# Four sums of activation quarters per token half, made by GpSimd in place of VectorE

**Trace summary.** The page is one execution under the profiler, slowest core; times in us unless marked ns, Lnnn a source line. Parts: engine busy times, 40 slices in busy tenths (PEclk is TensorE's granted clock), DMA queues, the critical chain, the costliest instruction groups (busy, mean ns, idle before and its releaser), DMA issues. The chain is left out here.

```text
span 3702.4 us, 44992 instructions
## 1 busy us (share of the span) xinstructions
PE 3255.8 (88%) x15808; PEld 2615.5 (71%) x15808; DVE 2537.4 (69%) x4800; ACT 1831.9 (49%) x3051; POOL 371.0 (10%) x587
## 2 busy tenths in 40 slices
PE   3797888799797799878789989979989999999999
PEld 3675666677685577665567768768868887888877
DVE  5542588887793667776766557777788875565676
ACT  2310478787773788778866653332232222322233
POOL 0010011110100100000000000011212120000141
PEclk7898989899897799989989999989999999999999
DMA  6354333322335432111101124644454445664565
GB/s 206 102 194 142 101 93 104 96 85 71 100 106 161 143 103 76 46 46 32 45 28 36 35 96 159 205 163 149 154 178 150 149 152 206 227 227 159 192 213 208
DMA packets 334618, 475.95 MB, mean 129 GB/s; under 512 B 29057, under 2 KB 218705, under 8 KB 333985
## 3 DMA queue, kind: packets, MB, share of 16 engines
q1 hardware_dynamic: 285936, 308.29, 26.6%
q0 software_dynamic: 48464, 164.88, 12.6%
HBM read 316.07 MB, written 156.98 MB: 128 GB/s over the span
## 5 line engine op out<-in xcount | busy, mean ns | idle before, releaser
L2066 PE MATMUL m_ps<-m_h,w_hi 128*128 128x512 f32 x1792 | 560.7, 394 | 42.5 <-DVE m_h L1704 21.0
L2066 PEld LDWEIGHTS m_ps<-m_h,w_hi 128*128 128x128 f32 x1792 | 340.6, 191 | 117.4 <-DVE m_h L1704 30.4
L904 DVE SCALAR_TENSOR_TENSOR rank<-spare,iw,rank 128x1024 f32<-128x1024 f32 (+5 forms) x330 | 332.0, 1021 | 75.2 <-ACT spare L833 69.9
L2083 PE MATMUL m_ps<-w_hi,a_hi 128*128 128x512 f32 x896 | 350.6, 391 | 12.0 <-DVE w_lo L1912 8.9
L2066 PE MATMUL m_ps<-m_h,w_lo 128*128 128x512 f32 x896 | 352.3, 393 | 0.0
L2083 PE MATMUL m_ps<-w_lo,a_hi 128*128 128x512 f32 x896 | 350.1, 391 | 0.0
L2083 PE MATMUL m_ps<-w_hi,a_lo 128*128 128x512 f32 x896 | 349.8, 390 | 0.0
L833 ACT ACTIVATE spare<-isps 128x1024 f32<-128x1024 f32 (+5 forms) x352 | 280.3, 813 | 120.4 <-PE isps L801 85.2
L801 PE MATMUL isps<-ki,iq_hi 128*128 128x512 f32 (+3 forms) x608 | 239.8, 395 | 93.7 <-ACT spare L833 68.2
L2626 ACT ACTIVATE pt<-tps 128x512 f32<-128x512 f32 (+1 forms) x432 | 233.3, 573 | 109.4 <-PE tps L2565 52.6
L2565 PE MATMUL tps<-ident,probs 128*128 128x128 f32 x1632 | 239.6, 287 | 44.0 <-DVE probs L2781 27.3
(11 more groups left out here) (281 smaller groups left out, 7037.2 us busy)
## 6 DMA issues: line engine op xcount, KB each, us to landing
w_raw<-in_w_ff SPq DMA_DIRECT2D x136, 512.0 KB, 5.3
dram_aop<-a_out POOLq DMA_DIRECT2D x224, 256.0 KB, 2.6
a_lo<-dram_aop SPq DMA_DIRECT2D x56, 1024.0 KB, 5.2
ada_w<-in_w_ada POOLq DMA_DIRECT2D x16, 1024.0 KB, 8.7
q_hi<-dram_proj_hi SPq DMA_DIRECT2D x128, 128.0 KB, 3.0
q_lo<-dram_proj_lo SPq DMA_DIRECT2D x128, 128.0 KB, 3.1
iq_hi<-dram_proj_hi SPq DMA_DIRECT2D x224, 64.0 KB, 2.5
iq_lo<-dram_proj_lo SPq DMA_DIRECT2D x224, 64.0 KB, 2.5
```

The lines of the kernel that those rows point to most:

```text
L904: nc.vector.scalar_tensor_tensor(out=dst, in0=got, scalar=w, in1=dst, op0=ALU.mult, op1=ALU.add).then_inc(s_acc, 1)
L2066: mm = nc.tensor.matmul(ps[:, b], w[:, m % WOPS, k, :], hop[:, j, h, :, k, :], start=fresh and k == 0 and i == 0, stop=k == KH - 1 and i == 2,
L2083: mm = nc.tensor.matmul(ps[:, t], a[:, c % RING, k, t * P:(t + 1) * P], w[:, c % RING, k, :], start=first and i == 0, stop=last and i == 2 ...
```

**Old kernel.**

| | before |
|---|---|
| median of 3 runs | 3706.13 us (3704.58 to 3712.05) |
| profiled execution | 3704.16 us, span 3702.4 us |
| TensorE busy | 3255.8 us (88%) |
| VectorE busy | 2537.4 us (69%) |
| ScalarE busy | 1831.9 us (49%) |
| GpSimd busy | 371.0 us (10%) |

**Reference program.**

```python
h2 = rmsnorm(x, norm2_g[l]) * (1.0 + sc2) + sh2
ff = jnp.einsum('bsf,fd->bsd',
                jnp.square(jax.nn.relu(jnp.einsum('bsd,df->bsf', h2, w_ff1[l]))), w_ff2[l])
x = x + g2 * ff
return rmsnorm(x, final_g)
```

**Modification.** The functions `sum_s1` to `sum_s4` move from VectorE's program to GpSimd's, with the same operands and the same semaphore. New waits keep the two engines apart: `S2` waits for `S1`'s lower part, `S4` for `S2`'s, and VectorE's `h_low` of `S2` and `S4` waits for the sum. The first half's four sums stand at the start of GpSimd's program for this stage. The second half's first three stand ahead of slice 15's stores, and the fourth between the stores of slices 15 and 16.

```diff
--- before.py
+++ after.py
@@ -1372,8 +1372,38 @@
 
         @block.gpsimd
         def _(pool):
+            def sum_s1(half):
+                for n in range(2):
+                    pool.wait_ge(q_hs[n], 64 * (half + 1))
+                nc.gpsimd.tensor_tensor(hs[:, 1], hs[:, 0], hs[:, 1], ALU.add).then_inc(c_hs, 1)
+
+            def sum_s3(half):
+                pool.wait_ge(q_h[P_S2], 64 * (half + 1))
+                nc.gpsimd.tensor_tensor(hs[:, 0], h_lo(P_S2).bitcast(F32), hs[:, 0], ALU.subtract).then_inc(c_hs, 1)
+
+            def sum_s2(half):
+                pool.wait_ge(c_hs, 4 * half + 1)
+                pool.wait_ge(c_hl, 7 * half + 2)
+                nc.gpsimd.tensor_tensor(hs[:, 1], hs[:, 1], h_lo(P_S2).bitcast(F32), ALU.subtract).then_inc(c_hs, 1)
+
+            def sum_s4(half):
+                pool.wait_ge(q_h[P_S4], 64 * (half + 1))
+                pool.wait_ge(c_hs, 4 * half + 3)
+                pool.wait_ge(c_hl, 7 * half + 3)
+                nc.gpsimd.tensor_tensor(hs[:, 1], h_lo(P_S4).bitcast(F32), hs[:, 1], ALU.subtract).then_inc(c_hs, 1)
+
+            sum_s1(0)
+            sum_s3(0)
+            sum_s2(0)
+            sum_s4(0)
             for n in range(NS):
                 half, row = n // PER, n % PER * P
+                if n == PER - 1:
+                    sum_s1(1)
+                    sum_s3(1)
+                    sum_s2(1)
+                if n == PER:
+                    sum_s4(1)
                 for at, op in ((1, P_A11), (2, P_A22), (3, P_A12), (5, P_S1), (6, P_S3), (7, P_S2), (8, P_S4)):
                     pool.wait_ge(c_a, 8 * n + at)
                     pool.dma_start(scr.aop[op, row:row + P, half * GT:(half + 1) * GT],
@@ -1701,25 +1731,9 @@
                     src = h_lo(j).bitcast(F32)
                 else:
                     src = hs[:, 0 if j == P_S3 else 1]
+                if j in (P_S2, P_S4):
+                    dve.wait_ge(c_hs, 4 * half + (3 if j == P_S2 else 4))
                 nc.vector.tensor_tensor(h_lo(j), src, hop[:, j, 1].bitcast(F32), ALU.subtract).then_inc(c_hl, 1)
-
-            def sum_s1(half):
-                for n in range(2):
-                    dve.wait_ge(q_hs[n], 64 * (half + 1))
-                nc.vector.tensor_tensor(hs[:, 1], hs[:, 0], hs[:, 1], ALU.add).then_inc(c_hs, 1)
-
-            def sum_s3(half):
-                dve.wait_ge(q_h[P_S2], 64 * (half + 1))
-                nc.vector.tensor_tensor(hs[:, 0], h_lo(P_S2).bitcast(F32), hs[:, 0], ALU.subtract).then_inc(c_hs, 1)
-
-            def sum_s2(half):
-                dve.wait_ge(c_hs, 4 * half + 1)
-                nc.vector.tensor_tensor(hs[:, 1], hs[:, 1], h_lo(P_S2).bitcast(F32), ALU.subtract).then_inc(c_hs, 1)
-
-            def sum_s4(half):
-                dve.wait_ge(q_h[P_S4], 64 * (half + 1))
-                dve.wait_ge(c_hs, 4 * half + 3)
-                nc.vector.tensor_tensor(hs[:, 1], h_lo(P_S4).bitcast(F32), hs[:, 1], ALU.subtract).then_inc(c_hs, 1)
 
             def w1_sums12(n):
                 if n >= NS:
@@ -1795,16 +1809,12 @@
                 if t == 15:
                     w1_low(0, 3)
                     w1_sum3(0)
-                    sum_s1(0)
 
             steps(dve, step, gates, early)
             h_low(0, P_S1)
-            sum_s3(0)
-            sum_s2(0)
             h_low(0, P_S2)
             h_low(0, P_A12)
             h_low(0, P_S3)
-            sum_s4(0)
             h_low(0, P_S4)
             h_low(0, P_A22)
             for slot in range(2):
@@ -1825,10 +1835,6 @@
                 if n:
                     sums_c(n - 1)
                 w1_sum4(n)
-                if turn:
-                    sum_s1(1)
-                if after:
-                    sum_s4(1)
 
                 dve.wait_ge(c_p1, n + 1)
                 part(n, 1, tmp[:, 0], tmp[:, 1], 2)
@@ -1843,14 +1849,12 @@
                 w1_low(n + 1, 0)
                 if turn:
                     h_low(1, P_A11)
-                    sum_s3(1)
                 if after:
                     h_low(1, P_A22)
 
                 part(n, 1, tmp[:, 0], tmp[:, 2], 4)
                 if turn:
                     h_low(1, P_S1)
-                    sum_s2(1)
                 w1_low(n + 1, 1)
 
                 stored(n, P_A22)
```

**Forecast.** TensorE was taken to be busy through the MLP's first stage outside the two half starts, so a shift there reaches the end; 0 + 4.8 + 2 + 0.5 was given as 7 us slower, 3712.8 us, range 3707 to 3719.

**Effect.** About level: a run takes 0.34% more time than it did.

The changed kernel takes 3717.47 us (median of 7 runs, 3714.48 to 3726.72) against 3706.13 us before: 11.3 us slower, ratio 1.0034 with a 95% interval of 1.0021 to 1.0046, which is 7.8 to 17.0 us.

What follows compares the result with a forecast made beforehand.

Steps and rivals of the forecast that it cites:

- 0 + 4.8 + 2 + 0.5: Microseconds added: first half 0, second half's later fourth sum 4.8, matmuls at the lower clock 2, eight handoffs between engines 0.5.
- The first half costs about 0: First token half of the MLP: earlier starts pay for slower sums, the fourth ending at 2434.7 against 2434.56 before.
- the first two sums are made early, off the path: First half: the first two of its four sums on GpSimd were taken to lie outside the chain TensorE waits on.
- One sum takes 5.5 us: Each GpSimd sum, estimated as twice the 2.8 us of an add half its size, against 2.28 us on VectorE.
- The second half's third sum ends 1.3 us later, the fourth 4.8: Second half: third sum ends near 2747.1 instead of 2745.86; fourth, behind the slice before's stores, near 2771.0 instead of 2766.26.
- Restart at the lower clock, 2 us: Second half: after TensorE's wait of some 9 us, twelve matmuls at the lower clock cost about 2 us more.
- The way to the other side: GpSimd streams a contiguous 2048-element sum in about 4 us, shortening each half's two chained sums: about 3705 us; chance of faster 0.06.

**Why the prediction was right in direction and range, and where it was wrong.**

The forecast was 3712.8 us, slower by 7 us, with 3707 to 3719 as the range; measured were 3717.5 us, slower by 11.3. (The forecast's own terms, 0 + 4.8 + 2 + 0.5, add up to 7.3 us, which from 3706.13 makes 3713.4.) The direction and the range held, though the greatest chance, 0.50, had gone to a change within 0.2%, and 0.44 to slower. Some of the steps did not hold, and a cause was missing that made nearly the whole cost of the first half; that the range held all the same is in part luck, as an oversized term hid part of it. In what follows S1, S3, S2 and S4 are the four sums of a token half in the order in which they are made; behind each come its upper part, made by ScalarE, and its lower part, made by VectorE.

**The main cause.** A GpSimd sum with two inputs of 128 x 2048 elements in SBUF stops VectorE's instructions that read two inputs from SBUF, and some that read one, until it is done, and is itself stopped by one that began first. In the first half nearly all of the cost comes by this (6.4 us, of which one sum that nobody was waiting for yet made 4.8); in the second half it adds to the slower sums on the path, which the prediction had. In the changed kernel VectorE's instructions of 0.17, 0.75, 0.68 and 2.28 us took 2.53, 4.45, 4.67 and 6.04 us beside four of the sums, and VectorE's busy time rose by 5 us though 18 us of sums had left it. With eight more sums added to the kernel before, which nobody waits for, VectorE's 0.68 us instruction took 4.19 us and each slice 0.42 us more; with eight instructions that only write, as long as 3.55 us, both stayed as they were. The Trainium skill, "SBUF — State Buffer", section "Who interferes with whom", says that a VectorE instruction with two SBUF inputs contends with a GpSimd instruction that reads SBUF, not with one that only writes it, and that whoever is first holds the lock for the whole instruction. These traces agree, with 4.19 us against 0.69 us. The same section of the Trainium skill counts `tensor_scalar` among those that can be stopped; the scaling of `x` at 4.45 us in place of 0.75 agrees.

**"The first half costs about 0": wrong.** With only the first half's sums on GpSimd the kernel was slower by 6.3 us (ratio 1.0017, 1.0007 to 1.0026). The step that failed is "the first two sums are made early, off the path". Early they are, but S1 ran into the stage before, stopped VectorE there, and TensorE, left waiting, went on at a granted clock of 0.54 for six microseconds (19 matmuls in place of 31). With S1 alone back on VectorE, the stretch of the first half (from the first load into the tile of the sums to VectorE's three joint activation sums of slice 14) fell by 4.8 of the 6.9 us by which it had been longer, and TensorE's granted clock stayed at 1.00. The rest fits S3, which stopped the last scaling of `x` for 3.7 us; no run took S3 alone away. The chain itself, third and fourth sum, was even as forecast: from VectorE's last piece of `h2` to the upper part of S4 it took 20.5 us in place of 20.3. That is luck in part, as the two sums took 4.49 and 6.42 us, the second held up by an instruction of VectorE that had begun first, and so together 10.9 us, close to the 11.0 us that the forecast had for them.

**"One sum takes 5.5 us": too long.** That was twice a mean of 2.8 us, and the mean held waits: of those sixteen adds the shortest took 2.38 us and the median 2.47; the longest took 3.52. The stretch of the trace from which this price came showed the missing cause as well. Near 3500 us in the kernel before, VectorE's lower part `a_lo`, which takes 2.29 us with no GpSimd add beside it, took 4.50 us beside one (timeline of the kernel before):

```profile
3502.95 2.48 POOL L1400 TENSOR_TENSOR total<-total,residual 128x1024 f32<-128x1024 f32 x1
3503.08 4.50 DVE L1909 TENSOR_TENSOR a_lo<-a_lo,a_hi 128x2048 fp32r<-128x2048 f32 x1
...
3572.04 2.29 DVE L1909 TENSOR_TENSOR a_lo<-a_lo,a_hi 128x2048 fp32r<-128x2048 f32 x1 [2.36 <-ACT a_hi L1492]
```

So the prediction could have read from that trace that the two engines stop one another. In the changed kernel free sums took 4.49 to 4.62 us; the longer ones, 4.88 to 6.42 us, had met an instruction of VectorE that began first. The Trainium skill, "GPSIMD Engine Reference", section "Elementwise — side-by-side cycle accounting", has 4497 ns for a two-input add of 2048 float32 against 2293 ns on VectorE; this trace agrees, 4.49 against 2.28 us. With 4.6 us in place of 5.5, the prediction's own sum would have been -1.7 us for the first half, +2.9 for the second, +2 for the clock and +0.5, about 4 us slower. So the oversized sum hid part of what the missing cause added.

**"The second half's third sum ends 1.3 us later, the fourth 4.8": right in kind, short in size.** Against the joint sums of slice 14 they ended 4.4 and 7.0 us later. S3 on GpSimd stretched VectorE's lower part of S1 from 2.28 to 6.04 us, and S2, which waits for that part, starts 3.8 us later by it. The fourth sum does come late behind a slice's stores, as the prediction had it, but that place alone does not set the cost: with the sum started 8 us earlier, ahead of four of those stores, the kernel still took 3719.2 us (ratio 1.0032), since the sum then stopped VectorE for 3.9 us in a full stretch.

**"Restart at the lower clock, 2 us": right for the two traces compared.** Behind a wait of 8.21 us the granted clock was 0.57, and the lag grew from 7.0 us at the product to 9.3 us at the next slice's sums. But without the change TensorE restarts at full clock there only in some executions. From slice 14's joint sums to slice 16's it takes 59.8 and 60.3 us in two traces where VectorE makes the second half's sums and the granted clock behind the last wait was 1.00, and 62.0 to 62.9 us in three where it was 0.63 to 0.76; it takes 69.2 and 69.6 us where GpSimd makes the sums in the changed order. So the second half's cost is about 8 us, and with its sums alone on GpSimd the kernel was slower by 8.9 us (1.0014 to 1.0033).

**The way to the other side** was a sum of about 4 us, with 3705 us. The sums came close to that, 4.5 us, and the kernel was slower all the same: the price per instruction did not decide it.

What stays open: how the second half's 8 us divide between stops and slower sums; no run separates them. From one trace, 1.5 of the 7.0 us come with the lower part of S1 (3.8 us of stop, less the 2.2 us of S3's sum that VectorE no longer makes), 2.8 with the third sum, which took 4.88 us in place of 2.28, and 2.6 with the fourth, which took 4.60.

**What to carry to other kernels.**

Work moved from VectorE to GpSimd was not off VectorE here, where it reads SBUF: count each such instruction as time in which VectorE may stand still, and put it where VectorE waits anyway, where here 3.5 us of stop cost 0.42 us. An instruction that no one waits for can still cost, by whom it stops; look at what the other engine does at that moment, in the stage before too. And when a price is taken from a mean, look at the median or the shortest of the group, for the mean may hold the very contention that the sum leaves out; and look at what the other engine's instructions take beside the group.

**What the hardware showed that I had not expected.**

- GpSimd's two-input sum and VectorE's instructions with two SBUF inputs exclude each other: 0.68 us became 4.03 to 4.67, 1.23 became 5.49, 2.28 became 6.04 and 6.63, and a sum of 4.5 us became up to 6.54.
- Instructions of one SBUF input can be stopped too: a scaling of 128 x 4 elements took 2.53 us in place of 0.17. Others were not: just before it a scaling of 128 x 1 elements and a reduction of 128 x 512 ran within the same sum in their usual 0.15 and 0.68 us.
- An instruction that reads one input from PSUM ran beside each of the eight added sums in its usual 0.69 us, and GpSimd's fill of 128 x 4096 elements (3.55 us) stopped nothing.
- One stop of VectorE of 2.4 us cost twice that (the stage fell behind by 2.3 us at the stop and by another 2.3 us at the next piece of `h2`), since TensorE behind it went on at a granted clock of 0.54 for six microseconds.
